# A hybrid attention, pooling and mixture-of-experts layer: two split steps of the attention loop moved apart

## The chip, the core and the metric

The kernel is one launch on one core of one Trainium2 chip. The metric is the device time of that launch in microseconds, as the median of its runs. PE is TensorE, ACT is ScalarE, DVE is VectorE, POOL is GpSimd and SP is SyncE.

## What is computed

One layer of a trunk with 2048 tokens of width 1024: RMS norm and modulation, a mixer of stick-breaking attention and multi-scale pooling, an output projection, a hierarchical mixture of experts, and a final norm. The change lies in the attention. Cut to that part, the reference is

```python
proj = h @ w_in                       # h: 2048 x 1024
q, k, v, ... = split(proj)            # 8 heads of 64 for each of q, k, v
z = einsum('bhtd,bhsd->bhts', q, k) / sqrt(64)
log_stay = where(past, log_sigmoid(-z), 0)
log_between = cumsum(log_stay, reverse=True) - log_stay
a = where(past, exp(log_sigmoid(z) + log_between), 0)
o = einsum('bhts,bhsd->bhtd', a, v)
```

## The kernel before

The kernel is a row of phases with a barrier between them; the attention is the third of them (some 206 to 1008 us of the span). Float32 products are made of three products of float32r parts: each operand is split into a high part, which ACT casts, and a low part, which DVE makes by a subtraction (source minus high part).

**The attention phase** makes PAIRS = 4 passes, one for each pair of heads (g = 0 to 3), each a round of a hardware loop on every engine. A pass has two halves.

*Projections.* The transposed hidden state (1024 x 2048, in DRAM as hT_rows) is read in PIECES = 32 pieces of 128 x 512. SP loads piece n into one of four slots of `x` (load_x, L580 to L585). ACT casts it to `piece_high` (split_piece, L720 to L724), and DVE makes `piece_low` (split_piece, L807 to L810, through `low`, L805). PE multiplies it with the pair's weights for q, k and v (L631 to L638). `piece` has three slots. A load into a used slot waits for the low part of the piece four earlier.

*Steps.* N = 40 steps (n = 0 to 39), each 128 queries by up to 512 keys for the two heads. For step n PE makes the scores (scores, L650), ACT the sigmoid (stays, L753), DVE a scan over it (L862), PE transposes the result (turn, L665), ACT copies it out of PSUM (keep_turned, L763), and a unit of four steps later PE multiplies it with the differences of v (weigh, L676). The steps are software-pipelined by the order written in each engine's program:

- PE at n: turn(n), scores(n + 2), then one weigh for the unit before (L699 to L704);
- ACT at n: keep_turned(n), stays(n + 2), and behind steps 21 and 33 the four copies of a finished output block (finish, L772) (L787 to L797);
- DVE at n: the scans of the two heads of step n, each waiting for its stays (L846 to L863).

The diagonal steps (n = 0 to 3, 16 to 19, 28 to 31, 36 to 39) have 512, 384, 256 and 128 keys; the others have 512.

**What the change touches.** The first three pieces of the next pass are split during the steps of this pass, in the order PIECES_AT = (24, 27, 30). At such an n ACT casts the piece ahead of keep_turned(n), which is behind stays(n + 1) (L788 to L790), and DVE makes the low part ahead of the scans of step n, behind the scans of step n - 1 (L847 to L849). Both stand under a branch that holds for all passes but the last. SP loads the four x slots for them (under such a branch too) behind the store of the first output block, which waits for the finish behind step 21 (L599 to L603). The other stores follow. On POOL, a loop beside it loads, casts and splits the next pass's three weight blocks (L564 to L576).

Of the kernel before, what the change touches and what calls it, by code (L numbers as in the profile page):

```python
# [33 lines left out]
PAIRS = SBW // P  # L34
# [461 lines left out]
def attention_phase(nc, ins, const, hT_dram, oT_dram, w_loaded):  # L496
# [7 lines left out]
    CHUNKS = SEQ // BANK  # L504
    RING, X_RING, PROD_RING = 3, 4, 5
# [7 lines left out]
    PIECES = CHUNKS * KD  # L513
    last_unit = {q: u for u, (q, k) in enumerate(units) if k == CHUNKS - 1}
    FINISH_AT = {CHUNK * (u + 2) + 1: q for q, u in last_unit.items() if CHUNK * (u + 2) + 1 < N}
    PIECES_AT = (24, 27, 30)
    with ExitStack() as stack:
        s = Scope(nc, stack, "att")
        PARTS = ("high", "low")
# [22 lines left out]
        x_loaded = s.sems("x_loaded", X_RING)  # L542
# [35 lines left out]
        @block.sync  # L578
        def _(sp):
            def load_x(g, n):  # L580

                if n >= X_RING:
                    sp.wait_ge(piece_low, g * PIECES + (n - X_RING + 1))
                k, c = n % KD, n // KD
                sp.dma_start(x[:, n % X_RING], hT_dram[k * P:(k + 1) * P, c * BANK:(c + 1) * BANK]).then_inc(x_loaded[n % X_RING], 16)  # L585

            def store_o(g, q):

                sp.wait_ge(o_done, g * TILES + (CHUNK * (q + 1) + 1))
                sp.dma_start(oT_dram[ds(g * P, P), q * BANK:(q + 1) * BANK], o[:, q % 2]).then_inc(o_stored[q % 2], 16)  # L590

            sp.sem_inc(o_stored[0], 16)
            sp.sem_inc(o_stored[1], 16)
            for n in range(X_RING):
                load_x(0, n)
            with sp.Fori(0, PAIRS) as g:
                for n in range(X_RING, PIECES):
                    load_x(g, n)
                store_o(g, 0)  # L599
                with sp.If(g < PAIRS - 1):  # L600
                    sp.wait_ge(piece_low, g * PIECES + PIECES)
                    for n in range(X_RING):
                        load_x(g, n)  # L603
                for q in range(1, CHUNKS):
                    store_o(g, q)
            for u in range(2):
                sp.wait_ge(o_stored[u], 16 + 8 * CHUNKS * PAIRS)

        @block.tensor
        def _(pe):  # L610
# [107 lines left out]
        @block.scalar  # L718
        def _(act):
            def split_piece(g, n):  # L720

                act.wait_ge(x_loaded[n % X_RING], g * (16 * PIECES // X_RING) + 16 * (n // X_RING + 1))
                act.wait_ge(piece_used, g * PIECES + (n + 1))
                act.copy(piece[0][:, n % RING], x[:, n % X_RING]).then_inc(piece_high, 1)  # L724

            def take(g, c):

                tokens = slice(c * BANK, (c + 1) * BANK)
                act.wait_ge(piece_used, g * PIECES + (RING + KD * (c + 1)))
                q_bank, k_bank, v_bank = banks[c % 2]  # L730
                act.copy(queries[0][:, tokens], q_bank).then_inc(high_done, 1)
                act.copy(keys[0][:, tokens], k_bank).then_inc(high_done, 1)
                act.copy(vT[:, tokens], v_bank).then_inc(high_done, 1)
                if c >= 2:
                    copy_dv(g, c - 2)

            def copy_dv(g, c):
                act.wait_ge(dv_turned, g * CHUNKS + (c + 1))
                act.copy(dv[:, c * CHUNK:(c + 1) * CHUNK].rearrange("p t n -> p (t n)"), acc[:, c % 2]).then_inc(dv_done, 1)


            act.sem_inc(o_done, 1)
            for j, off in enumerate((0, K_OFF, V_OFF)):
                act.dma_start(raw0[j], w_in[:, :, off:off + P]).then_inc(w0_loaded[j], 16)
            for j in range(3):
                act.wait_ge(w0_loaded[j], 16)
                act.copy(w[0][:, j], raw0[j]).then_inc(w_high, 1)
            for n in range(RING):
                split_piece(0, n)
            with act.Fori(0, PAIRS) as g:  # L750
                projections(act, g, split_piece, take)

                def stays(n):  # L753
                    m = steps[n][3]
                    for h in range(2):
                        act.wait_ge(z_done, at(g, n, h))
                        if n >= 2:

                            act.wait_ge(prod_done, at(g, n - 2, h))
                        act.activation(stay[:, n % 2, h, 0:m * P], z[:, 2 * (n % 2) + h, 0:m * P], ACT.Sigmoid,  # L760
                                       scale=-HD ** -0.5).then_inc(stay_done, 1)

                def keep_turned(n):  # L763
                    u, i, lead, m = steps[n]
                    for h in range(2):
                        act.wait_ge(turn_done, at(g, n, h))
                        if u >= 2 and i == 0:
                            act.wait_ge(pv_done, g * U + (u - 1))
                        act.copy(prodT[u % 2][:, h, lead:CHUNK, i * P:(i + 1) * P],  # L769
                                 turned[:, h, 0:m * P].rearrange("p (b t) -> p b t", t=P)).then_inc(prodT_done, 1)  # L770

                def finish(q):  # L772
                    act.wait_ge(pv_done, g * U + (last_unit[q] + 1))

                    act.wait_ge(o_stored[q % 2], g * (8 * CHUNKS) + 16 * (q // 2 + 1))
                    for i in range(CHUNK):
                        t = q * CHUNK + i
                        act.activation(o[:, q % 2, i * P:(i + 1) * P], acc[:, q % 2, i * P:(i + 1) * P], ACT.Identity,
                                       bias=v_first[:, t:t + 1]).then_inc(o_done, 1)

                stays(0)
                act.wait_ge(high_done, g * (3 * CHUNKS) + 3 * CHUNKS)
                act.copy(v_first[:], vT[:, 0:SEQ].rearrange("p (t c) -> p t c", c=P)[:, :, 0]).then_inc(v_pad, 1)
                stays(1)
                copy_dv(g, CHUNKS - 2)
                copy_dv(g, CHUNKS - 1)
                for n in range(N):  # L787
                    if n in PIECES_AT:  # L788
                        with act.If(g < PAIRS - 1):
                            split_piece(g + 1, PIECES_AT.index(n))  # L790
                    keep_turned(n)
                    if n + 2 < N:
                        stays(n + 2)
                    if n in FINISH_AT:
                        if FINISH_AT[n] == 0:
                            act.wait_ge(v_pad, g + 2)
                        finish(FINISH_AT[n])  # L797
                for q in range(CHUNKS):
                    if q not in FINISH_AT.values():
                        finish(q)  # L800

        @block.vector
        def _(dve):
# [3 lines left out]
            def split_piece(g, n):  # L807

                dve.wait_ge(piece_high, g * PIECES + (n + 1))
                low(piece[1][:, n % RING], x[:, n % X_RING], piece[0][:, n % RING]).then_inc(piece_low, 1)  # L810
# [31 lines left out]
            with dve.Fori(0, PAIRS) as g:  # L842
                projections(dve, g, split_piece, take)
                step_v(g, CHUNKS - 1)

                for n, (u, i, lead, m) in enumerate(steps):  # L846
                    if n in PIECES_AT:  # L847
                        with dve.If(g < PAIRS - 1):
                            split_piece(g + 1, PIECES_AT.index(n))  # L849
                    first = units[u][0] == units[u][1]  # L850
                    for h in range(2):
                        dve.wait_ge(stay_done, at(g, n, h))
                        if n >= PROD_RING:
                            dve.wait_ge(turn_done, at(g, n - PROD_RING, h))
                        start = 1.0
                        if n >= 1:
                            dve.wait_ge(prod_done, at(g, n - 1, h))
                        if not first:
                            end = steps[n - CHUNK][3] * P
                            start = prod[:, (n - CHUNK) % PROD_RING, h, end - 1:end]  # L860
                        mask = const["causal"][:, 0:m * P] if first else const["causal"][:, P:P + 1].to_broadcast([P, m * P])
                        dve.tensor_tensor_scan(prod[:, n % PROD_RING, h, 0:m * P], stay[:, n % 2, h, 0:m * P], mask, start,  # L862
                                               ALU.mult, ALU.max).then_inc(prod_done, 1)  # L863
# [1171 lines left out]
```

## Time and profile before

| | us |
|---|---|
| median of 3 runs | 2808.25 |
| lowest, highest | 2807.62, 2812.53 |
| the profiled execution | 2803.41 |
| its span | 2801.4 |

| engine | busy us | share of the span |
|---|---|---|
| PE | 2462.0 | 88% |
| DVE | 1637.8 | 58% |
| ACT | 1295.6 | 46% |
| POOL | 452.5 | 16% |

The span is the time from the first to the last record of the profiled execution; 2.01 us of it lie around the span. All times of rows count from the span's start. Busy times are those of the whole span, so they say little of one stage: the passes of the attention are read by windows and timelines. The granted TensorE clock stands in them as a share of its full speed.

### The profile page before, as it was taken

How to read it: one execution, taken by the hardware profiler on the slowest of the kernel's cores; microseconds unless marked ns; L12 is line 12 of the kernel's file. 1: busy time of each engine (PE TensorE's matmuls, PEld its weight loads, DVE VectorE, ACT ScalarE, POOL GpSimd, SP SyncE). 2: the span in 40 equal slices, each digit the busy share in tenths (PEclk: the TensorE clock that was granted, in tenths of full speed). 3: DMA queues.
4: the chain of work that ended last, by engine and by line, in shares of the span. 5: the costliest groups of instructions: out<-in, count | busy, mean ns of one | idle time of the engine just before them, and what ended most of it. 6: DMA issues, size and time to landing. Idle time of an engine off the chain costs nothing. (4 is left out here: it accounts for less than half of the span.)

```text
span 2801.4 us, 38302 instructions
## 1 busy us (share of the span) xinstructions
PE 2462.0 (88%) x11726; PEld 1880.7 (67%) x11727; DVE 1637.8 (58%) x1638; ACT 1295.6 (46%) x1836; POOL 452.5 (16%) x447
## 2 busy tenths in 40 slices
PE   4978989989989979999999799939999999999940
PEld 2757547547547548787878588838888888888830
DVE  5654763754754854445354354467667875568839
ACT  3524663654654752323232222216556764457724
POOL 1000200200100015253535011001111111111123
PEclk7989999999999989999999999959999999999975
DMA  7425004013013045555555444328768985679898
GB/s 250 152 83 143 24 27 110 23 43 98 28 41 81 5 140 161 181 155 181 161 173 160 126 158 151 134 89 334 304 236 330 386 345 219 227 284 404 345 357 325
DMA packets 232927, 502.38 MB, mean 179 GB/s; under 512 B 20098, under 2 KB 136834, under 8 KB 208131
## 3 DMA queue, kind: packets, MB, share of 16 engines
q1 hardware_dynamic: 190244, 364.34, 36.7%
q0 software_dynamic: 28384, 103.82, 10.8%
q10 hardware_dynamic: 14208, 33.04, 3.0%
q8 instruction: 53, 0.87, 0.1%
q14 instruction: 38, 0.31, 0.0%
HBM read 416.74 MB, written 84.41 MB: 179 GB/s over the span
## 5 line engine op out<-in xcount | busy, mean ns | idle before, releaser
L1654 DVE TENSOR_TENSOR moe_low<-moe_raw,moe_high 128x2048 fp32r<-128x2048 f32 x192 | 431.0, 2284 | 76.8 <-ACT moe_high L1755 76.8
L1755 ACT CAST moe_high<-moe_raw 128x2048 fp32r<-128x2048 f32 x192 | 357.3, 1911 | 51.5 <-issue 38.0
L862 DVE TENSOR_TENSOR_SCAN att_prod<-att_stay,att_prod,all_causal 128x512 f32<-128x512 f32 x192 | 241.7, 1311 | 48.0 <-ACT att_stay L760 47.9
L672 PEld LDWEIGHTS att_turned<-all_ident,att_prod 128*128 128x128 f32 x1088 | 125.0, 149 | 161.4 <-DVE att_prod L862 128.8
L963 PE MATMUL mix_gate_ps<-mix_hT_high,mix_wg_high 128*128 128x512 f32 x512 | 201.1, 393 | 25.9 <-DVE mix_hT_low L1073 17.5
L805 DVE TENSOR_TENSOR att_piece_low<-att_x,att_piece_high 128x512 fp32r<-128x512 f32 x128 | 88.3, 691 | 221.9 <-ACT att_piece_high L724 221.1
L672 PE MATMUL att_turned<-all_ident,att_prod 128*128 128x128 f32 x1088 | 171.4, 297 | 44.9 <-DVE att_prod L862 41.5
L769 ACT COPY att_prodT<-att_turned 128x512 f32<-128x512 f32 (+3 forms) x320 | 155.6, 530 | 114.5 <-PE att_turned L672 113.8
L965 PE MATMUL mix_gate_ps<-mix_hT_high,mix_wg_low 128*128 128x512 f32 x512 | 200.0, 391 | 0.0
L964 PE MATMUL mix_gate_ps<-mix_hT_low,mix_wg_high 128*128 128x512 f32 x512 | 200.0, 391 | 0.0
L1102 DVE TENSOR_TENSOR mix_gate<-mix_gate,mix_branch_ps 128x512 f32<-128x512 f32 x64 | 43.9, 686 | 242.8 <-PE mix_branch_ps L965 242.8
L760 ACT ACTIVATE att_stay<-att_z 128x512 f32<-128x512 f32 (+3 forms) x320 | 154.4, 536 | 40.0 <-PE att_z L660 38.7
L685 PE MATMUL att_acc<-att_prodT,att_dv 128*64 128x512 f32 (+3 forms) x640 | 153.4, 567 | 0.0
L724 ACT CAST att_piece_high<-att_x 128x512 fp32r<-128x512 f32 x128 | 79.6, 623 | 157.5 <-PE att_z L636 92.9
L1689 PE MATMUL moe_gate<-moe_high,moe_hT_high 128*128 128x512 f32 x352 | 143.9, 409 | 8.0 <-DVE moe_low L1654 8.0
L1058 ACT ACTIVATE mix_gate<-mix_gate_ps 128x512 f32<-128x512 f32 x64 | 38.3, 598 | 228.7 <-PE mix_gate_ps L965 228.7
L1689 PE MATMUL moe_up<-moe_high,moe_hT_high 128*128 128x512 f32 x352 | 143.1, 407 | 0.0
L1689 PE MATMUL moe_down<-moe_high,moe_act_hT_high 128*128 128x512 f32 x352 | 139.9, 398 | 2.8 <-DVE moe_act_hT_low L1847 2.8
L1690 PE MATMUL moe_gate<-moe_low,moe_hT_high 128*128 128x512 f32 x352 | 139.9, 397 | 0.0
L1691 PE MATMUL moe_gate<-moe_high,moe_hT_low 128*128 128x512 f32 x352 | 139.8, 397 | 0.0
L1691 PE MATMUL moe_down<-moe_high,moe_act_hT_low 128*128 128x512 f32 x352 | 139.7, 397 | 0.0
L1690 PE MATMUL moe_down<-moe_low,moe_act_hT_high 128*128 128x512 f32 x352 | 139.7, 397 | 0.0
(286 smaller groups left out, 5529.8 us busy)
## 6 DMA issues: line engine op xcount, KB each, us to landing
moe_raw<-in_w_exp_gate SPq DMA_DIRECT2D x64, 1024.0 KB, 7.1
moe_raw<-in_w_exp_up SPq DMA_DIRECT2D x64, 1024.0 KB, 8.6
moe_raw<-in_w_exp_down SPq DMA_DIRECT2D x64, 1024.0 KB, 7.8
att_x<-hT_rows SPq DMA_DIRECT2D x128, 256.0 KB, 3.2
mix_raw_g<-in_w_in SPq DMA_DIRECT2D x64, 512.0 KB, 4.0
y_rows<-moe_y ACTq DMA_DIRECT2D x44, 512.0 KB, 8.2
mix_raw_mod<-in_w_ada POOLq DMA_DIRECT2D x32, 512.0 KB, 5.3
y_rows<-moe_zero SPq DMA_DIRECT2D x21, 512.0 KB
```

The source lines that it names most:

```text
L672: mm = pe.transpose(turned[:, h, b * P:(b + 1) * P], prod[:, n % PROD_RING, h, b * P:(b + 1) * P], const["ident"][:])
L760: act.activation(stay[:, n % 2, h, 0:m * P], z[:, 2 * (n % 2) + h, 0:m * P], ACT.Sigmoid, scale=-HD ** -0.5).then_inc(stay_done, 1)
L769: act.copy(prodT[u % 2][:, h, lead:CHUNK, i * P:(i + 1) * P], turned[:, h, 0:m * P].rearrange("p (b t) -> p b t", t=P)).then_inc(prodT_don ...
L862: dve.tensor_tensor_scan(prod[:, n % PROD_RING, h, 0:m * P], stay[:, n % 2, h, 0:m * P], mask, start, ALU.mult, ALU.max).then_inc(prod_don ...
L963: pe.matmul(to, w[0][:, k], x[0][:, k], start=(k == 0), stop=False)
L964: pe.matmul(to, w[0][:, k], x[1][:, k], start=False, stop=False)
L965: mm = pe.matmul(to, w[1][:, k], x[0][:, k], start=False, stop=(k == blocks - 1))
L1654: eng.tensor_tensor(low[:, c], raw[:, c], high[:, c].bitcast(F32), ALU.subtract).then_inc(low_done[c], 1)
L1689: pe.matmul(to, x[0][:, k], w_high, start=(k == 0), stop=False)
L1690: pe.matmul(to, x[0][:, k], w_low, start=False, stop=False)
L1691: mm = pe.matmul(to, x[1][:, k], w_high, start=False, stop=(k == 2 * k_half - 1))
L1755: act.copy(high[:, c], raw[:, c]).then_inc(high_done[c], 1)
```

## The change

Three things are edited, all in the attention phase.

1. DVE makes the low part of a piece two steps behind the step where ACT casts it: ahead of the scans of steps 26, 29 and 32. ACT's casts stay at 24, 27 and 30.
2. The branch around the casts and that around the low parts go. So in the last pass as well three pieces are cast and split, which nobody reads.
3. SP issues the four loads of x as soon as the last low part of this pass's projections is made, ahead of the store of the first output block, in all four passes. The stores of all blocks follow. At the end SP waits for the loads of the last pass.

```diff
--- before.py
+++ after.py
@@ -513,7 +513,7 @@
     PIECES = CHUNKS * KD
     last_unit = {q: u for u, (q, k) in enumerate(units) if k == CHUNKS - 1}
     FINISH_AT = {CHUNK * (u + 2) + 1: q for q, u in last_unit.items() if CHUNK * (u + 2) + 1 < N}
-    PIECES_AT = (24, 27, 30)
+    PIECES_AT, LOW_BEHIND = (24, 27, 30), 2
     with ExitStack() as stack:
         s = Scope(nc, stack, "att")
         PARTS = ("high", "low")
@@ -596,15 +596,15 @@
             with sp.Fori(0, PAIRS) as g:
                 for n in range(X_RING, PIECES):
                     load_x(g, n)
-                store_o(g, 0)
-                with sp.If(g < PAIRS - 1):
-                    sp.wait_ge(piece_low, g * PIECES + PIECES)
-                    for n in range(X_RING):
-                        load_x(g, n)
-                for q in range(1, CHUNKS):
+                sp.wait_ge(piece_low, g * PIECES + PIECES)
+                for n in range(X_RING):
+                    load_x(g, n)
+                for q in range(CHUNKS):
                     store_o(g, q)
             for u in range(2):
                 sp.wait_ge(o_stored[u], 16 + 8 * CHUNKS * PAIRS)
+            for n in range(X_RING):
+                sp.wait_ge(x_loaded[n], PAIRS * (16 * PIECES // X_RING) + 16)
 
         @block.tensor
         def _(pe):
@@ -786,8 +786,7 @@
                 copy_dv(g, CHUNKS - 1)
                 for n in range(N):
                     if n in PIECES_AT:
-                        with act.If(g < PAIRS - 1):
-                            split_piece(g + 1, PIECES_AT.index(n))
+                        split_piece(g + 1, PIECES_AT.index(n))
                     keep_turned(n)
                     if n + 2 < N:
                         stays(n + 2)
@@ -844,9 +843,8 @@
                 step_v(g, CHUNKS - 1)
 
                 for n, (u, i, lead, m) in enumerate(steps):
-                    if n in PIECES_AT:
-                        with dve.If(g < PAIRS - 1):
-                            split_piece(g + 1, PIECES_AT.index(n))
+                    if n - LOW_BEHIND in PIECES_AT:
+                        split_piece(g + 1, PIECES_AT.index(n - LOW_BEHIND))
                     first = units[u][0] == units[u][1]
                     for h in range(2):
                         dve.wait_ge(stay_done, at(g, n, h))
```

## Rows read from the trace of the kernel before

**Rows 1.** The page: engine totals, then two groups (busy, mean ns | idle before)

```profile
PE 2462.0 (88%) x11726; PEld 1880.7 (67%) x11727; DVE 1637.8 (58%) x1638; ACT 1295.6 (46%) x1836; POOL 452.5 (16%) x447
...
L805 DVE TENSOR_TENSOR att_piece_low<-att_x,att_piece_high 128x512 fp32r<-128x512 f32 x128 | 88.3, 691 | 221.9 <-ACT att_piece_high L724 221.1
...
L724 ACT CAST att_piece_high<-att_x 128x512 fp32r<-128x512 f32 x128 | 79.6, 623 | 157.5 <-PE att_z L636 92.9
```

**Rows 2.** Windows by pass, steps 20-31: length, PE, PEld, DVE, ACT, POOL, PEclk, DMA

```profile
350.13:396.33 46.20, 36.11 (x206) 18.70 (x204) 27.21 (x28) 26.02 (x56) 0.00 (x0) 0.89 0.11 29
553.73:598.27 44.54, 35.28 (x206) 18.39 (x204) 27.10 (x28) 26.12 (x56) 0.00 (x0) 0.92 0.10 30
755.71:799.66 43.95, 35.29 (x206) 18.40 (x204) 27.09 (x27) 26.00 (x56) 0.00 (x0) 0.92 0.10 31
951.56:983.35 31.79, 31.79 (x206) 16.99 (x204) 25.65 (x25) 24.07 (x53) 0.00 (x0) 1.00 0.03 10
```

**Rows 3.** Timeline, DVE, pass 2: start, us, instructions [idle before <-releaser]

```profile
770.03 0.69 DVE L805 TENSOR_TENSOR att_piece_low<-att_x,att_piece_high 128x512 fp32r<-128x512 f32 x1 [3.74 <-ACT att_piece_high L724]
...
785.01 0.69 DVE L805 TENSOR_TENSOR att_piece_low<-att_x,att_piece_high 128x512 fp32r<-128x512 f32 x1 [6.04 <-ACT att_piece_high L724]
...
795.74 0.69 DVE L805 TENSOR_TENSOR att_piece_low<-att_x,att_piece_high 128x512 fp32r<-128x512 f32 x1 [3.73 <-ACT att_piece_high L724]
```

**Rows 4.** Timeline, ACT: the cast ahead of step 24, passes 0 and 2

```profile
365.66 0.62 ACT L724 CAST att_piece_high<-att_x 128x512 fp32r<-128x512 f32 x1 [1.75 <-DMA att_x<-hT_rows]
...
768.41 1.09 ACT L760 ACTIVATE att_stay<-att_z 128x512 f32<-128x512 f32 x2 [0.18 <-PE att_z L660]
769.38 0.62 ACT L724 CAST att_piece_high<-att_x 128x512 fp32r<-128x512 f32 x1
```

**Rows 5.** Timeline, PE, pass 1: two successive scores behind the first stall

```profile
572.76 0.79 PE L660 MATMUL att_z<-att_k_high,att_q_high 64*128 64x512 f32 x2
...
578.05 0.50 PE L660 MATMUL att_z<-att_k_high,att_q_high 64*128 64x512 f32 x2
```

**Rows 6.** Timeline, DVE, last pass: scans 24-26, 27, 29, 32-33

```profile
962.65 7.19 DVE L862 TENSOR_TENSOR_SCAN att_prod<-att_stay,att_prod,all_causal 128x512 f32<-128x512 f32 x6 [0.52 <-ACT att_stay L760]
970.30 2.46 DVE L862 TENSOR_TENSOR_SCAN att_prod<-att_stay,att_prod,all_causal 128x512 f32<-128x512 f32 x2 [0.46 <-ACT att_stay L760]
...
975.87 1.81 DVE L862 TENSOR_TENSOR_SCAN att_prod<-att_stay,all_causal 128x384 f32<-128x384 f32 x2 [0.30 <-ACT att_stay L760]
...
983.35 4.81 DVE L862 TENSOR_TENSOR_SCAN att_prod<-att_stay,att_prod,all_causal 128x512 f32<-128x512 f32 x4 [1.96 <-ACT att_stay L760]
```

**Rows 7.** Timeline, ACT, last pass: the copies of steps 24, 27 and 30

```profile
965.28 1.17 ACT L769 COPY att_prodT<-att_turned 128x512 f32<-128x512 f32 x2
...
974.19 1.07 ACT L769 COPY att_prodT<-att_turned 128x512 f32<-128x512 f32 x2 [0.51 <-PE att_turned L672]
...
981.61 0.65 ACT L769 COPY att_prodT<-att_turned 128x256 f32<-128x256 f32 x2 [0.68 <-PE att_turned L672]
```

**Rows 8.** Timeline, PE, last pass: the turns of steps 25, 26 and 29

```profile
967.66 1.09 PE L672 MATMUL att_turned<-all_ident,att_prod 128*128 128x128 f32 x8
...
970.58 1.09 PE L672 MATMUL att_turned<-all_ident,att_prod 128*128 128x128 f32 x8
...
978.84 0.87 PE L672 MATMUL att_turned<-all_ident,att_prod 128*128 128x128 f32 x6
```

**Rows 9.** Timeline, SP, pass 0: last loads, and the next pass's

```profile
261.82 13.05 SPq L585 DMA_DIRECT2D att_x<-hT_rows  x7
...
360.51 1.78 SPq L585 DMA_DIRECT2D att_x<-hT_rows  x4
```

**Rows 10.** Timeline, POOL, pass 0: the second weight load

```profile
291.74 0.91 POOL L568 DMA_DIRECT2D att_raw<-in_w_in  x1 [0.69 <-POOL att_w_low L576]
```

**Rows 11.** Windows, from the steps' head to step 20, passes 0 and 3

```profile
288.08:350.13 62.05, 55.11 (x328) 30.93 (x326) 50.03 (x45) 42.10 (x87) 13.96 (x9) 0.89 0.10 27
...
895.33:951.56 56.23, 52.10 (x328) 29.70 (x326) 43.92 (x44) 41.86 (x87) 0.00 (x0) 0.94 0.00 1
```

## The prediction

> **What bounds the kernel now.** The page comes first: PE is busy for 88% of the span [rows 1]. That is a mean over phases and says nothing yet of the attention. The useful lines of the page are the two groups of the split: the low parts cost 88.3 us of work on DVE but have 221.9 us of idle time ahead of them, nearly all put down to the cast. Most of that lies in the projections, where PE sets the pace and a waiting DVE costs nothing. So the question is what the nine low parts made between attention steps cost. The chain of waits doesn't help: it covers only the end of the kernel.
>
> The view that answers is the one of windows. The last pass does the same steps as the others but no pieces, so the kernel holds its own comparison. I cut each pass from the first scan of step 20 to the first scan of step 32, which encloses all three pieces. The windows are 46.20, 44.54, 43.95 and, without pieces, 31.79 us long [rows 2]. In the last one PE is busy for 31.79 us of 31.79 at the full granted clock: there PE is the bound, and ACT (24.07) and DVE (25.65) have slack. In the others PE has idle time of 46.20 - 36.11 = 10.09, 44.54 - 35.28 = 9.26 and 43.95 - 35.29 = 8.66 us, and is busy for 4.32, 3.49 and 3.50 us more for the same 206 matmuls. The granted clock is 0.89 to 0.92 there instead of 1.00: the stalls end in stretches at 1.2 GHz.
>
> The timeline says why. Ahead of the low part DVE sits idle for 3.74, 6.04 and 3.73 us in pass 2, each time until ACT's cast [rows 3]. On ACT the cast stands behind stays(n + 1) and starts as soon as that is through (768.41 plus 1.09 us, cast at 769.38) [rows 4]. So the scans of step n, queued on DVE behind the low part, wait until ACT is one whole step ahead, and PE's turn(n) waits for these scans with all that is queued behind it. Three times a pass the pipeline of the steps is drained. In pass 0 ACT itself also waits 1.75 us for the load of x [rows 4]. A stall goes on costing after it ends: behind the first one of pass 1 two successive scores are 578.05 - 572.76 = 5.29 us apart [rows 5], where a step takes 970.58 - 967.66 = 2.92 us at the full clock [rows 8].
>
> **Edit 1, the low part two steps later.** Its gain is the whole difference of the windows, if no stall is left: (46.20 - 31.79) + (44.54 - 31.79) + (43.95 - 31.79) = 14.41 + 12.75 + 12.16 = 39.32 us, of which PE's idle time is 28.01 and the slower clock 11.31.
>
> Is a stall left? I lay the moved instructions into the last pass. Piece 0: ACT reaches the place of the cast at 965.28 [rows 7], so it ends by 965.28 + 0.62 = 965.9. DVE reaches the low part when it has done the scans of steps 24 and 25, at 962.65 + 2/3 of 7.19 = 967.4 [rows 6]: 1.5 us later. Piece 1: the cast falls into the 0.51 us of idle time ahead of the copy at 974.19 [rows 7] and ends by 974.3; DVE comes to the low part about 0.3 us before 975.87 [rows 6], 1.3 us later. Piece 2: the cast fits into the 0.68 us ahead of the copy at 981.61 [rows 7]; the low part falls into the 1.96 us that DVE idles ahead of step 32 at 983.35 [rows 6]. So none waits where it would hold a scan.
>
> What do the casts and low parts themselves cost, with the stalls gone? DVE's 0.69 us ahead of step 26 moves the end of its scans from 962.65 + 7.19 = 969.84 to 970.5 at most. PE begins turn(26) at 970.58 and needs only the first head there, done half a step earlier [rows 6, 8]. Ahead of step 29, 0.69 us against 0.30 us of idle time moves the scans' end from 975.87 + 1.81 = 977.68 to 978.1; PE's turn(29) starts at 978.84 [rows 6, 8]. The delayed copies of step 24 (0.62 us, to about 967.1) are wanted by turn(25) at 967.66 [rows 7, 8]. PE, the bound, covers all of it. If that cover is thinner than the rows say, each piece could cost at most its two operations in full, 0.62 + 0.69 = 1.31 us. Below nothing there is no gain left, since PE is already full in the window that I compare with. Bounds for 12 pieces: 0 and 15.7 us. I take 0.5 us, near the lower end, since every place has a row with more slack than the operation needs.
>
> **Edit 2, no branches, and pieces in the last pass.** This adds three casts, three low parts and four loads to the last pass; they are in the 12 pieces above. The loads move 4 x 256 KB beside work that hardly uses the DMA engines (busy share 0.03 [rows 2]). Nothing behind the last pass needs them; SP's new wait at the end is for loads that landed some 100 us before, and queued behind it is only the barrier. The branches that go: in the last pass they are jumped over, and ahead of the copy at 974.19 ACT idles 0.51 us for PE [rows 7], which is the turn's, with no time put down to the branch. I count nothing. The Trainium skill (Runtime: NRT & Kernel Launch, Instruction fetch mechanics) says that a taken branch to a target outside the fetched pages stops the engine for a fetch; by it a few microseconds more could be won, but no row here shows such a stop.
>
> **Edit 3, the loads asked for early.** SP's queue: the loads wait for the last low part of the projections. The last seven loads of pass 0 go out from 261.82 to 274.5, one each 2.1 us, and the slots come free at the same pace [rows 9]; the first slot's successor is four pieces on, so the four early loads go out at about 283 to 285 us. In the place of before they went out from 360.51 and the first was there at 365.66 [rows 4, 9], 5.2 us later; moved, all have landed by some 290 us, 70 us before they are needed. The 1.75 us in pass 0 and the smaller wait in pass 1 go with that, and are within the 39.32. Moved past them on SP's queue is the store of block 0; it waits for the finish behind step 21, so it isn't later. On POOL the second weight load goes out at 291.74 [rows 10], behind them. The Trainium skill (DMA: Bandwidth & Descriptors, Issuing engines are not separate DMA queues) says that transfers of all issuing engines run on the same 16 engines and interleave, which speaks against loads put where POOL fetches weights; by it a weight load could come late. By the rows they miss each other by a microsecond or two.
>
> **The sum.** From the profiled execution's 2803.41 us: 2803.41 - 39.32 + 0.5 = 2764.6. The median of the runs is 4.84 us above that execution, so 2808.25 - 39.32 + 0.5 = **2769.4 us**. Everything behind the attention stands behind a barrier and moves forward as a whole.
>
> **The rivals.**
> - *The moved work lies in the path.* All 12 pieces at their upper bound: 2808.25 - 39.32 + 15.7 = 2784.6. For it: behind the finish DVE has three scan steps back to back (7.19 us) with no idle time between [rows 6], so 0.69 us there is felt by DVE. Against: PE starts its turns later than the scans end [rows 6, 8]. With the low parts alone in the path (12 x 0.69 = 8.3) it is 2777.
> - *The early loads push POOL's work under longer scans.* The head of the steps takes 62.05 us with POOL at work and 56.23 without [rows 11]: 5.82 us. Late weight loads would move POOL's casts and subtractions onto steps with more columns; if that doubled the price in three passes, it is 17.5 us: 2786.9. Against: the gap in time above.
> - *The wait moves and doesn't go* (slower). If ACT's cast were still not there when DVE gets to the low part two steps on, the stall would be as long as before and the last pass would pay it as well: 2808.25 + 12.16 = 2820.4. It decides against the change from a wait of 39.3 / 12 = 3.3 us for each piece; the cast would have to come 1.5 + 3.3 = 4.8 us later than I lay it. Only an ACT that runs a step and a half behind could do that, and it waits for PE, not the reverse [rows 7].
> - *Nothing changes*: what I call the piece's stall belongs to something else in passes 0 to 2. POOL is out of it, 0.00 us busy in all four windows [rows 2].
>
> **Chances.** Forecast 0.85; moved work in the path 0.08; POOL 0.04; wait moved 0.02; nothing 0.01. A measurement of this kernel can tell about 0.2% (5.6 us) from no change. Faster: 0.97, same 0.01, slower 0.02. The range of the forecast is 2765 to 2774 (the runs of before are up to 5 us apart); drawn to the low-parts case and most of the way to the full one, 2764 to 2782.
>
> **What would show it.** Right: the windows between the first scans of steps 20 and 32 are all four near 31.8 us, clock 1.00, PE with no idle time; no idle time ahead of the low parts put down to the cast; step 24 of pass 0 without a wait for a DMA. Wrong in edit 1: a window of 33 to 36 us, with PE waiting for DVE at turns 26 or 29. Wrong in edit 3: heads of the steps longer than 62 us, and POOL's weight loads landing late. Wrong altogether: idle time of 3 us or more ahead of the low parts at steps 26, 29 and 32.

## The result and the profile after

| | before | changed |
|---|---|---|
| median, us | 2807.93 (2804.88 to 2812.53, 4 runs) | 2762.1 (2759.27 to 2764.12, 4 runs) |
| ratio, 95% interval | | 0.9835 (0.9818 to 0.9852) |
| the profiled execution | 2803.41 | 2763.07 |
| its span | 2801.4 | 2761.1 |

A fourth run of the kernel before stands beside the three of its first median (2808.25 us), hence 2807.93. The kernel is 45.8 us faster where 38.8 were forecast, and the time lies 1.9 us below the range. From profiled execution to profiled execution the gain is 2803.41 - 2763.07 = 40.3 us, where 38.8 were forecast.

The page of the changed kernel, engine totals and the two groups that answer to [rows 1]:

```profile
PE 2449.2 (89%) x11726; PEld 1876.0 (68%) x11727; DVE 1639.6 (59%) x1641; ACT 1295.3 (47%) x1839; POOL 452.3 (16%) x447
...
L804 DVE TENSOR_TENSOR att_piece_low<-att_x,att_piece_high 128x512 fp32r<-128x512 f32 x131 | 90.2, 690 | 182.4 <-ACT att_piece_high L724 181.2
...
L724 ACT CAST att_piece_high<-att_x 128x512 fp32r<-128x512 f32 x131 | 81.4, 623 | 158.5 <-PE att_z L636 95.9
```

There are three pieces more (131), and the idle time ahead of the low parts is 39.5 us less (221.9 to 182.4), though more of them are made. The windows from the first scan of step 20 to that of step 32, passes 0 to 3 (they answer to [rows 2]; columns as there):

```profile
346.92:378.72 31.80, 31.80 (x206) 16.99 (x204) 27.20 (x28) 25.41 (x56) 0.00 (x0) 1.00 0.03 10
536.37:568.17 31.80, 31.80 (x206) 17.00 (x204) 27.19 (x27) 25.41 (x56) 0.00 (x0) 1.00 0.03 10
726.21:758.01 31.80, 31.80 (x206) 16.99 (x204) 27.20 (x27) 25.41 (x56) 0.00 (x0) 1.00 0.03 10
910.36:942.16 31.80, 31.80 (x206) 16.99 (x204) 27.20 (x27) 25.41 (x56) 0.00 (x0) 1.00 0.03 10
```

All four are what the last pass alone was: PE busy without a gap at the full granted clock. They sum to 39.28 us less (166.48 to 127.20). The timeline of DVE in pass 0 of the changed kernel answers to [rows 3, 6]:

```profile
358.02 4.81 DVE L860 TENSOR_TENSOR_SCAN att_prod<-att_stay,att_prod,all_causal 128x512 f32<-128x512 f32 x4 [0.53 <-ACT att_stay L760]
362.75 0.67 DVE L804 TENSOR_TENSOR att_piece_low<-att_x,att_piece_high 128x512 fp32r<-128x512 f32 x1
363.33 4.81 DVE L860 TENSOR_TENSOR_SCAN att_prod<-att_stay,att_prod,all_causal 128x512 f32<-128x512 f32 x4
368.60 2.34 DVE L860 TENSOR_TENSOR_SCAN att_prod<-att_stay,all_causal 128x512 f32<-128x512 f32 x2 [0.46 <-ACT att_stay L760]
370.85 0.67 DVE L804 TENSOR_TENSOR att_piece_low<-att_x,att_piece_high 128x512 fp32r<-128x512 f32 x1
371.44 1.80 DVE L860 TENSOR_TENSOR_SCAN att_prod<-att_stay,all_causal 128x384 f32<-128x384 f32 x2
...
376.77 0.69 DVE L804 TENSOR_TENSOR att_piece_low<-att_x,att_piece_high 128x512 fp32r<-128x512 f32 x1
```

No low part holds up a scan. The first two start as soon as the scans before them are through. On ACT the casts of the same pass (they answer to [rows 4, 7]):

```profile
360.58 0.62 ACT L724 CAST att_piece_high<-att_x 128x512 fp32r<-128x512 f32 x1
361.09 1.09 ACT L769 COPY att_prodT<-att_turned 128x512 f32<-128x512 f32 x2
...
368.94 0.63 ACT L724 CAST att_piece_high<-att_x 128x512 fp32r<-128x512 f32 x1
369.57 1.08 ACT L769 COPY att_prodT<-att_turned 128x512 f32<-128x512 f32 x2
...
376.12 0.62 ACT L724 CAST att_piece_high<-att_x 128x512 fp32r<-128x512 f32 x1
```

The cast of piece 0 ends at 361.2, the low part starts at 362.75: 1.5 us, as laid out. For piece 1 it is 369.6 and 370.85: 1.3 us. Piece 2 has no such margin: its cast ends at 376.74 and the low part starts at 376.77, some 0.1 us after the scans of step 31 are through. It lies in the time that DVE idles ahead of step 32, of which 1.26 us are left behind it, so nothing waits for it. The wait of the first cast for its load is gone.

### The profile page after: what moved, and what is told of

It reads as the page before. It is cut to its first block and busy times, and to the rows that moved or that the text cites. A ratio compares the mean times of both kernels' runs of the same rounds, so it can differ in the third digit from the quotient of the medians.

```text
span 2761.1 us, 38288 instructions
## 1 busy us (share of the span) xinstructions
PE 2449.2 (89%) x11726; PEld 1876.0 (68%) x11727; DVE 1639.6 (59%) x1641; ACT 1295.3 (47%) x1839; POOL 452.3 (16%) x447
## 5 line engine op out<-in xcount | busy, mean ns | idle before, releaser
L804 DVE TENSOR_TENSOR att_piece_low<-att_x,att_piece_high 128x512 fp32r<-128x512 f32 x131 | 90.2, 690 | 182.4 <-ACT att_piece_high L724 181.2
```

## The experiments

**One edit alone.** The first kernel keeps the branches and the late loads:

```diff
-    PIECES_AT = (24, 27, 30)
+    PIECES_AT, LOW_BEHIND = (24, 27, 30), 2
...
-                    if n in PIECES_AT:
+                    if n - LOW_BEHIND in PIECES_AT:
                         with dve.If(g < PAIRS - 1):
-                            split_piece(g + 1, PIECES_AT.index(n))
+                            split_piece(g + 1, PIECES_AT.index(n - LOW_BEHIND))
```

> Of the three edits only the first: the low parts two steps later; the branches and the late loads stay. If the wait of the low part is the whole cause: windows of passes 1, 2 and 3 of 31.8 us; in pass 0, where the cast still waits 1.75 us for its load, 32 to 34 us; the last pass has no pieces. Gain 37 to 39.3 us of the changed kernel's, whatever that is in this comparison. If the branches mattered, ACT's or DVE's branch would leave idle time at steps 24 to 32 and the windows would be 1 us or more above 31.8.

Measured: 2762.08 us, ratio to the kernel before 0.9842 (0.9826 to 0.9858); the changed kernel, run again beside it, 2763.61, 0.9849 (0.9829 to 0.9868). Its windows of passes 0 and 1, and ACT's first cast of pass 0:

```profile
345.68:378.06 32.38, 31.89 (x206) 16.96 (x204) 27.41 (x28) 25.34 (x56) 0.00 (x0) 1.00 0.15 42
535.80:567.60 31.80, 31.80 (x206) 16.99 (x204) 27.30 (x28) 25.54 (x56) 0.00 (x0) 1.00 0.14 42
```

```profile
361.09 0.62 ACT L724 CAST att_piece_high<-att_x 128x512 fp32r<-128x512 f32 x1 [1.62 <-DMA att_x<-hT_rows]
```

So the move of the low parts is the whole gain within the intervals. With the branches in place the window of pass 1 is 31.80 us, as without them: they cost nothing. A load that comes 1.62 us late costs 0.6 us once the low part no longer hangs on the cast.

The second kernel has only the early loads:

```diff
-                store_o(g, 0)
                 with sp.If(g < PAIRS - 1):
                     sp.wait_ge(piece_low, g * PIECES + PIECES)
                     for n in range(X_RING):
                         load_x(g, n)
-                for q in range(1, CHUNKS):
+                for q in range(CHUNKS):
                     store_o(g, q)
```

> Of the three edits only the early loads, under their branch; low parts at the step of the cast. If the wait for the load is a small part: the idle time of 1.75 us ahead of the first cast of pass 0 goes, the first stall of pass 0 shrinks from 5.6 to about 3.8 us, and the three windows are near 44 us each: gain 0 to 3 us. If it were the load that made the stalls, most of the gain would come.

Measured: 2805.31 us, ratio 0.9993 (0.9981 to 1.0004): not told from no change. The first stall of pass 0 shrank as expected:

```profile
361.54 0.69 DVE L804 TENSOR_TENSOR att_piece_low<-att_x,att_piece_high 128x512 fp32r<-128x512 f32 x1 [3.74 <-ACT att_piece_high L723]
```

But the three windows were 47.24, 45.51 and 45.90 us in this execution, not 44 each: longer than in the profile of before, with less to wait for. PE was busy for longer in them, at a granted clock of 0.82 to 0.87. That was the first sign that a stall has no fixed price.

**The wait put back.** The changed kernel with the low parts zero and one step behind the casts. Theory A says that a stall has one price, theory B that its price differs with the clock behind it:

```diff
-    PIECES_AT, LOW_BEHIND = (24, 27, 30), 2
+    PIECES_AT, LOW_BEHIND = (24, 27, 30), 0
```

> The changed kernel with the low parts back at the step of the cast: no branches, early loads, pieces in all four passes. It leaves the wait as the only difference to the changed kernel, and gives four windows with stalls instead of three. Theory A (one price for a stall): all four windows 43.5 to 44.5 us, time 2808 + 12 - 2 = 2818 us. Theory B (the price differs by the granted clock behind the stall): the windows scatter by 1 us or more between passes that run the same instructions, with mean clocks of 0.88 to 0.93 that go with them, and their mean is 45 to 46 us; time 2815 to 2825. If the branches were what cost, the time would be well under 2808 us.

Measured: 2820.19 us, ratio 1.0045 (1.0032 to 1.0059), 58 us above the changed kernel's first median (2762.1), from 12 stalls; everything else of the change is in place. Its four windows, with PE's busy time and the granted clock:

```profile
349.05:392.93 43.88, 35.33 (x206) 18.40 (x204) 27.10 (x27) 25.93 (x56) 0.00 (x0) 0.92 0.02 7
550.71:594.46 43.75, 35.37 (x206) 18.40 (x204) 27.10 (x27) 25.93 (x56) 0.00 (x0) 0.92 0.02 7
751.67:798.64 46.97, 38.88 (x204) 20.23 (x204) 27.21 (x27) 25.93 (x56) 0.00 (x0) 0.83 0.02 6
950.52:996.28 45.76, 37.67 (x204) 19.56 (x204) 27.10 (x28) 25.85 (x56) 0.00 (x0) 0.86 0.02 7
```

Passes 1 and 2 run the same instructions on the same engines; one window takes 43.75 us and the other 46.97. PE's idle time is 8.4 and 8.1 us, so the difference is PE's busy time (35.37 and 38.88), with clocks of 0.92 and 0.83. Theory A's 43.5 to 44.5 us hold for two of the four windows only, so theory B stands: the wait has a price, and what the clock adds to it differs from window to window.

With one step (LOW_BEHIND = 1):

> The changed kernel with the low parts one step behind the cast instead of two. The rows put the cast of step n directly behind stays(n + 1), for which the scans of n + 1 wait anyway: the low part waits some 1 us, and the scans start 1.2 to 1.5 us late, against a slack of PE's turns of about 0.7 us. Expected: windows of 33 to 35 us, idle time ahead of the low parts of 0.5 to 1.2 us; time 5 to 12 us over the changed kernel. If one step is enough, the windows are 31.8 us as with two.

Measured: 2766.76 us (2757.14 to 2771.19), ratio 0.986 (0.9843 to 0.9876). All four windows are 33.22 or 33.23 us, and DVE waits ahead of each low part, as in pass 0:

```profile
360.19 0.69 DVE L804 TENSOR_TENSOR att_piece_low<-att_x,att_piece_high 128x512 fp32r<-128x512 f32 x1 [0.76 <-ACT att_piece_high L724]
...
369.45 0.69 DVE L804 TENSOR_TENSOR att_piece_low<-att_x,att_piece_high 128x512 fp32r<-128x512 f32 x1 [1.47 <-ACT att_piece_high L724]
...
377.15 0.69 DVE L804 TENSOR_TENSOR att_piece_low<-att_x,att_piece_high 128x512 fp32r<-128x512 f32 x1 [1.77 <-ACT att_piece_high L724]
```

```profile
345.87:379.10 33.23, 32.32 (x206) 16.96 (x204) 27.23 (x27) 25.66 (x56) 0.00 (x0) 1.00 0.03 9
```

The waits were a little longer than expected, but they cost 1.43 us a window: small gaps, and the clock stays at 1.00. The median is 4.7 us above the 2762.1 of the changed kernel, where 5 to 12 were expected, and its runs are 14 us apart, so the comparison rests on the windows: one step gives most of the gain (33.2 us), two give all of it (31.8).

**The clock by itself.** The kernel with stalls in all passes, but PE transposes a constant while it would idle:

```diff
-    PIECES_AT, LOW_BEHIND = (24, 27, 30), 2
+    PIECES_AT, LOW_BEHIND = (24, 27, 30), 0
...
                     for h in range(2):
+                        if n in PIECES_AT and h == 0:
+                            pe.wait_ge(prodT_done, at(g, n - 1, h))
+                            for f in range(24):
+                                pe.transpose(turned[:, 0, (f % 4) * P:(f % 4 + 1) * P], const["ident"][:], const["ident"][:])
                         pe.wait_ge(prod_done, at(g, n, h))
```

> As the run before (low parts at the step of the cast), but TensorE transposes a constant 24 times (about 3.1 us at the full clock) into a region that is overwritten next, in each of the twelve stalls, in place of idling. The wait of the low part is as long as before; only the granted clock can change. If 3.5 us a window are the slow clock behind the stalls, as the last pass taken off suggests: PE's clock stays near 1.00, the windows drop to 40 to 42 us and agree between passes within 0.5 us; 10 to 16 us less time than the run without the filling. If the clock costs nothing, the windows stay at 44 to 46 us or grow by what the 24 transposes stick out.

Measured: 2804.06 us, 16.1 us less than without the filling (2820.19), with 288 transposes more. Its windows:

```profile
346.49:388.12 41.63, 40.13 (x278) 24.82 (x276) 27.02 (x27) 25.75 (x56) 0.00 (x0) 1.00 0.02 7
545.75:587.39 41.64, 40.14 (x278) 24.82 (x276) 27.02 (x27) 25.75 (x56) 0.00 (x0) 1.00 0.02 7
745.66:787.29 41.63, 40.13 (x278) 24.81 (x276) 27.02 (x28) 25.77 (x56) 0.00 (x0) 1.00 0.02 7
938.25:979.89 41.64, 40.14 (x278) 24.82 (x276) 27.02 (x28) 25.76 (x56) 0.00 (x0) 1.00 0.02 7
```

The scatter of 3.2 us between windows is gone; what is left is 41.63 - 31.80 = 9.8 us a window of wait, with whatever of the filling sticks out. Without the filling PE idles 8.1 to 8.6 us a window, so an estimate of the filling's own part is 9.8 - 8.3 = 1.5 us. Against the filled kernel the clock behind the stalls added 2.1 to 5.3 us a window (43.75 to 46.97 against 41.63), and by PE's busy time above 31.80 us it added 3.5 to 7.1. The Trainium skill (TensorE: Matmul & The Clock Gate, What's actually happening) says that the array's clock is at 1.2 GHz by default and that activity releases it. The trace agrees: with the filling in place of idle time the granted clock is 1.00 in all four windows.

**The moved work by itself.** The changed kernel without the casts and low parts between steps (so the next pass multiplies with old pieces):

```diff
-                        split_piece(g + 1, PIECES_AT.index(n))
+                        act.sem_inc(piece_high, 1)
...
-                        split_piece(g + 1, PIECES_AT.index(n - LOW_BEHIND))
+                        dve.wait_ge(piece_high, (g + 1) * PIECES + (PIECES_AT.index(n - LOW_BEHIND) + 1))
+                        dve.sem_inc(piece_low, 1)
```

> The changed kernel without the work of the pieces between the steps: the three casts and three low parts of each pass are left out and only their semaphores counted up, so the next pass multiplies with old pieces. It prices the moved work. My forecast takes 0.5 us for all 12 pieces with bounds of 0 and 15.7 us. Expected: windows of 31.8 us as in the changed kernel, time within 1 us of it. If the moved work lay in the path, the windows would be 1 to 4 us shorter.

Measured: windows of 31.80, 31.80, 31.81 and 31.79 us, DVE busy for 25.54 us instead of 27.20. The moved work costs nothing. The expectation for the whole was missed: 2795.44 us, some 33 more than the changed kernel. The excess lies outside the attention, behind the first load of an expert's gate weights; from there to the last such load it takes 773 us instead of 754. This kernel computes other values, which would route the tokens to other experts; that this is the reason was not shown.

**How large the gain is.** The two kernels again, unchanged, each four more times:

> The kernel before once more, unchanged, for its windows and for the spread of its time. Theory A (the stall has one price; the 7 us by which the measured gain was above 38.8 us are differences outside steps 20 to 31 and the scatter of few runs): the windows between the first scans of steps 20 and 32 are again within 0.5 us of 46.2, 44.5, 44.0 and 31.8 us. Theory B (the price of a stall differs from execution to execution, by how long the granted clock stays at half behind it, and the profiled execution of before drew a cheap one): the three windows with pieces sum to 5 us or more above 134.7 us, the last one stays at 31.8. The ratio to the kernel before is 1.000 within 0.001.

> The changed kernel once more, in five rounds beside the kernel before. Theory A: the gain narrows towards 39 to 41 us, ratio 0.9855 to 0.986. Theory B: it stays near 45 us, ratio about 0.984. In both all four windows are 31.8 us.

> The kernel before again, for three more windows with stalls and four more heads of the steps (first low part of q to the first scan of step 20). Nine stalled windows of passes that ran the same instructions have been 43.8 to 47.2 us so far, those without a stall 31.8 without exception. Theory B expects the sum of the three windows anywhere between 134 and 140 us; a sum near 134.5 for the third time would speak for one price and a rare dear one. The heads were 57.4 or 60 to 62 us in passes 0 to 2 of kernels of either kind; if they are draws of the clock too, some are short here as well.

> The changed kernel again: four windows of 31.8 us. Its heads tell whether the change shortens them: if all heads of passes 0 to 2 are below 60 us here and above 61 in the kernel before beside it, the change has a second effect; if they mix, they are scatter. Ratio 0.984 to 0.986.

> The kernel before, fourth trace of three windows. If the price of a stall is a draw with the mean of the 13 windows so far (45.2 us without a wait for the load, 46.4 us in pass 0), sums lie between 134 and 140 us again and the mean of all traces settles near 136 to 137 us. If it settles at 134.5, my forecast had the size right and the rest of the gain must be elsewhere.

> As the run before it, fifth trace. The heads of pass 0 were 61.6 to 62.2 us in all traces with stalls so far and 57.4 to 62.1 us in those without; before the first piece of pass 0 both kernels have run the same work, so if it is scatter a head near 57.5 us must turn up in a kernel with stalls too.

> The changed kernel, fourth trace: windows of 31.8 us, heads of passes 0 to 2 between 57.4 and 62.1 us, their sum over the four passes 233 to 241 us. If these sums stay 4 us below those of the kernel before, the change has an effect outside its windows; if they overlap, it is scatter.

> The changed kernel, fifth trace, with the same expectation: windows of 31.8 us, and heads that overlap with those of the kernel before if their differences are scatter.

Measured by their traces, with the first ones (us; windows of passes 0 to 2 summed; heads, from the last low part of q of the projections to step 20, summed over four passes):

| | before: span | windows | heads | changed: span | windows | heads |
|---|---|---|---|---|---|---|
| first | 2801.4 | 134.69 | 241.61 | 2761.1 | 95.40 | 240.18 |
| second | 2799.9 | 134.30 | 241.64 | 2757.8 | 95.40 | 236.77 |
| third | 2806.2 | 138.74 | 237.12 | 2759.6 | 95.39 | 235.52 |
| fourth | 2808.3 | 138.14 | 241.98 | 2758.4 | 95.39 | 236.75 |
| fifth | 2804.1 | 139.27 | 237.14 | 2764.1 | 95.35 | 238.90 |
| mean | 2804.0 | 137.0 | 239.9 | 2760.2 | 95.4 | 237.6 |

The windows of the fifth trace of before:

```profile
349.00:396.38 47.38, 37.47 (x204) 19.00 (x204) 27.20 (x27) 26.04 (x56) 0.00 (x0) 0.86 0.10 29
553.79:599.54 45.75, 37.13 (x204) 19.57 (x204) 27.21 (x28) 26.24 (x56) 0.00 (x0) 0.87 0.10 30
756.19:802.33 46.14, 37.42 (x204) 19.07 (x204) 27.22 (x28) 26.04 (x56) 0.00 (x0) 0.85 0.09 29
```

PE idles 139.27 - 112.02 = 27.3 us in them, against 28.0 in the trace that I forecast from; it is busy for 112.02 - 95.4 = 16.6 us more than needed, against 11.3 there. In the five traces the idle time is 26.7 to 28.0 us and the busy time above what is needed 11.2 to 16.7: it is the clock's part that differs. The second trace alone spoke for theory A (134.3 us, three windows within 0.5 us of the first ones); the third to fifth, 4 us and more above it, speak for theory B. The mean of the sums is 137.0 us, the gain in the windows 41.6 us, not 39.3.

The spans differ by 43.8 us in the mean. Of the other 2.2 us the heads hold 2.3, while the sums of one kernel's heads are up to 4.9 us apart. They go with the granted clock as well: in passes 0 to 2 of these ten traces a head takes 57.6 us where the clock in it is 1.00 (twice, once in each kernel), 59.8 us at 0.91 (three times), and 60.6 to 62.3 us at 0.86 to 0.89 (25 times). Whether the change has a part in the 2.3 us stays open: in pass 0, ahead of the first piece, all five traces of before have 61.7 to 62.2 us and the changed kernel 57.6 to 62.3, but the short head of before turned up in pass 1 of its third trace. The kernel before against itself gave ratios of 0.9992, 1.0002, 0.9997 and 0.9993, each with 1 in its interval. The changed kernel's were 0.9849 (0.9829 to 0.9868), 0.9834 (0.982 to 0.9847), 0.9842 (0.9824 to 0.9859) and 0.9831 (0.9813 to 0.9849). Over all runs it is 2762.4 us (21 runs) against 2807.0 (119 runs): 44.6 us.

**A faster one.** The traces show another gap, between the passes. In the changed kernel PE's last product of pass 0 and its first projection of pass 1:

```profile
398.62 3.23 PE L685 MATMUL att_acc<-att_prodT,att_dv 128*64 128x512 f32 x20
406.70 0.58 PE L636 MATMUL att_z<-att_piece_high,att_w_high 128*128 128x512 f32 x1 [4.85 <-issue]
```

The edit, for each of the five engines (POOL from 1):

```diff
-            with pe.Fori(0, PAIRS) as g:
+            for g in range(0, PAIRS):
```

> The changed kernel with the four passes written out instead of a hardware loop on each engine. In the changed kernel TensorE idles 4.85 us between the last product of a pass and the first projection of the next, with nothing that the profile shows to wait for, and runs at the lower clock behind that for some 5 us more. If that is the jump back of the loop, it goes: 3 x (4.85 + about 2.5) = 15 to 22 us less than the changed kernel, and the heads and windows stay. If the gap is ScalarE's table load or the store, it stays and the time is the same within 3 us.

Measured: 2739.56 us, ratio 0.9756 (0.9743 to 0.977), 22 us less than the changed kernel beside it (2761.5). The same place:

```profile
400.42 3.23 PE L685 MATMUL att_acc<-att_prodT,att_dv 128*64 128x512 f32 x20
403.58 0.50 PE L636 MATMUL att_z<-att_piece_high,att_w_high 128*128 128x512 f32 x1
```

The gap went with the loop, that is with its jump back and with what its registers needed there. From step 32 to the head of the next pass's steps it takes 89.78 us three times, against 95.7 to 97.0 in the changed kernel beside it: the gap, and the slower clock behind it. The Trainium skill (Runtime: NRT & Kernel Launch, Instruction fetch mechanics) says that a taken branch to a target outside the fetched pages waits for a fetch. The traces agree: around the gap, from 400 to 409 us, the changed kernel's has five packets of the two instruction queues (q8 and q14), that of the kernel written out has one. They don't tell which engine a packet is for. Behind ACT's last copies of pass 0 a cast now waits 2.01 us for its load. The load stands on SP's queue behind the stores; whether that order is the next limit there was not tried.

With the heads filled too, on top of that (cut to the edit in `turn`):

```diff
+                        if n in (1, 2, 3, 5, 6) and h == 0:
+                            pe.wait_ge(prodT_done, at(g, n - 1, h))
+                            for f in range(8):
+                                pe.transpose(turned[:, 0, (f % 4) * P:(f % 4 + 1) * P], const["ident"][:], const["ident"][:])
```

> As the run before, with eight transposes of a constant on TensorE ahead of the turns of steps 1, 2, 3, 5 and 6, where it waits for the scans while GpSimd slows VectorE. If the draws of the heads are the clock falling in those gaps, the heads of passes 0 to 2 are all near 57.5 us and agree within 1 us: up to 4 us less a pass than with a low clock, 5 to 10 us in the mean. If the filling sticks out, the heads are 1 to 4 us longer than 57.5.

Measured: 2742.11 us, ratio 0.9763 (0.975 to 0.9776), no better than without. The heads of passes 0 to 2 are 61.06, 60.17 and 60.27 us, 2.7 to 3.6 above 57.5: the second form of the expectation. The filling did raise the granted clock in them, to 0.94, 1.00 and 0.97 from 0.89, 0.89 and 0.94 without it. But PE is busy for 54.3 us in the one at 1.00, against 50.4 in an unfilled head at 1.00: the filling costs about what the clock gives back. It wasn't tried elsewhere.

## Why the prediction was right, and where it was wrong

- *What bounds, and the last pass as comparison*: held. The four windows are 31.80 us.
- *No stall left, with margins of 1.5 and 1.3 us*: held to a tenth (timelines above), and piece 2 without a margin holds nothing up; one step less and the wait is back.
- *The moved work at 0.5 us, bounds 0 and 15.7*: 0.0 us in the windows; leaving the work out shortens none.
- *Branches nothing, early loads within the gain*: held. With the branches kept the windows are 31.80 us, and the early loads alone aren't told from no change. The early loads missed POOL's weight load: in pass 0 they left from 279.84 on, it at 288.88.
- *The sum against the profiled execution*: 2764.6 forecast, 2763.07 measured. The windows gave 39.28 us where 39.32 were forecast. That the rest comes so near is in part luck: each of the two is one draw of a clock that differs between executions.
- *Wrong: the term of 39.32 us in its part of 11.31 us for "the slower clock", and with it the 4.84 us that I carried over unchanged from one execution to the median.* I took one execution's sum of windows as their price. In five traces it was 134.3 to 139.3 us, and 134.7, the one used, is near the cheap end. The idle part was about right (27.5 us in the mean, where the term has 28.01); the clock's part is 14.2 us in the mean and up to 16.7, where the term has 11.31. The distance of an execution from the median isn't a constant to be added on both sides: the changed kernel's profiled execution was 1.0 us above its median, not 4.84 below, and 2.3 of the 4.84 us were the draw of the very stalls that the change removes (137.0 - 134.7). With 41.6 us in place of 39.32 the sum gives 2767.1. Of the remaining 5 us, 1.3 are the first three runs of before (median 2808.25, against 2807.0 over 119 runs), 0.5 is the moved work, which cost nothing, and 2.3 lie in the heads, where a part of the change is not shown; the last 0.9 was not located. So the clock's part explains 2.3 of the 7.3 us of the miss. The lower end at 2764 held no room for a dearer draw.
- The rivals: moved work in the path, POOL's work pushed later and a wait that moves were each shown absent, by the kernel without the work, by heads that didn't grow, and by low parts with at most some 0.1 us of idle time ahead of them.

## What to carry to other kernels

When an operation is slipped into another engine's software pipeline, ask behind what its producer stands. Here a consumer in the same step as its producer drained the pipeline (windows of 44 to 47 us), one step later cost little (33.2), and two steps later nothing (31.8). A pass that lacks the operation prices the stalls of one execution, here to a tenth of a microsecond, but a stall that lets TensorE's clock fall has a price with a spread: read it in several windows or executions and give the range the room of the dearest.

## What I had not expected of the hardware

- The same instructions took 43.75 and 46.97 us in two passes of one execution, by the granted clock behind the stalls alone (0.92 and 0.83). The clock behind TensorE's idle time cost 2.1 to 5.3 us a window against the same kernel with the gaps filled; pointless transposes in the gaps took 16 us off it.
- At the end of a pass of the hardware loop PE was without work for 4.85 us, and written out the kernel is 22 us faster for three such places.
